# Whole transfers for the first three refills and the last two blocks of a weight ring

**Profiler page.** The page is one execution under the profiler, slowest core; times in us unless marked ns, Lnnn a source line. Parts: engine busy times, 40 slices in busy tenths (PEclk is TensorE's granted clock), DMA queues, the critical chain, the costliest instruction groups (busy, mean ns, idle before and its releaser), DMA issues.

```text
span 1647.9 us, 23231 instructions
## 1 busy us (share of the span) xinstructions
PE 1609.4 (98%) x9692; PEld 1012.5 (61%) x9699; DVE 786.8 (48%) x1321; ACT 337.4 (20%) x563; POOL 144.4 (9%) x140
## 2 busy tenths in 40 slices
PE   8999999999999999989999999999999999999998
PEld 6876686555544555457887887888655554455554
DVE  4899845334333333435553354555533433334343
ACT  4225542101010101033222222232210101010112
POOL 0030001111110111000000000000111111011100
PEclk9999999999999999999999999999999999999999
DMA  8212148999999999984222132126799999999995
GB/s 311 103 52 103 43 181 345 423 422 422 421 424 424 424 423 423 425 330 153 71 83 103 52 103 101 53 103 253 299 422 424 421 421 423 425 422 423 423 424 230
DMA packets 67852, 474.94 MB, mean 288 GB/s; under 512 B 8720, under 2 KB 21056, under 8 KB 41760
## 3 DMA queue, kind: packets, MB, share of 16 engines
q1 hardware_dynamic: 58528, 455.10, 67.6%
q10 hardware_dynamic: 3072, 10.18, 1.6%
q0 software_dynamic: 6144, 8.13, 1.4%
HBM read 475.75 MB, written 6.29 MB: 293 GB/s over the span
## 4 chain that ended last, share of the span: by engine, by line
PE 84%; DMA 7%; DVE 6%; ACT 2%; issue 1%; DVEq 0%; SPq 0%; ACTq 0%
PE psum L960 26%; PE psum L992 12%; PE psum L872 10%; PE psum L874 10%; PE psum L873 10%; PE psum L1106 7%; DMA in_uT<-in_expert_w_up 2%; DMA in_pair<-in_expert_w_up 2%; DVE xs L1896 2%; PE psum L974 2%; DMA raw<-in_odd_w_in 2%; PE psum L983 1%; DVE w_lo L697 1%; PE psum L1324 1%; PE psum L1005 1%
## 5 line engine op out<-in xcount | busy, mean ns | idle before, releaser
L2264 DVE TENSOR_TENSOR h<-h,psum 128x512 f32<-128x512 f32 x240 | 154.2, 684 | 226.3 <-PE psum L1106 226.3
L2514 POOL DMA_INDIRECT x_e<-xs_dram,quarter_of x128 | 128.2, 1002 | 1330.8 <-DVE quarter_of L2198 659.7
L697 DVE TENSOR_TENSOR w_lo<-raw,w_hi 128x2048 fp32r<-128x2048 f32 x46 | 105.4, 2291 | 171.8 <-ACT w_hi L691 171.8
L691 ACT ACTIVATE w_hi<-raw 128x2048 fp32r<-128x2048 f32 x46 | 88.1, 1915 | 305.0 <-PE psum L874 303.9
L992 PE MATMUL psum<-raw,hidT 128*64 128x512 f32 x640 | 145.3, 596 | 0.1
L872 PE MATMUL psum<-w_hi,uT_hi 128*128 128x512 f32 x352 | 139.6, 397 | 3.4 <-DVE h L2388 1.4
L2243 DVE SCALAR_TENSOR_TENSOR y_lo<-psum,rt,y_hi 128x512 fp32r<-128x512 f32 x66 | 49.2, 748 | 193.0 <-ACT y_hi L1666 193.0
L874 PE MATMUL psum<-w_lo,uT_hi 128*128 128x512 f32 x352 | 137.8, 391 | 0.0
L873 PE MATMUL psum<-w_hi,uT_lo 128*128 128x512 f32 x352 | 137.7, 391 | 0.0
L1666 ACT ACTIVATE y_hi<-psum,rt 128x512 fp32r<-128x512 f32 x62 | 42.6, 687 | 388.0 <-PE psum L1106 289.1
L1106 PE MATMUL psum<-y_hi,to_token 64*128 64x512 f32 (+1 forms) x464 | 106.6, 445 | 6.6 <-DVE y_lo L2243 6.6
(11 more groups left out here) (276 smaller groups left out, 2442.8 us busy)
## 6 DMA issues: line engine op xcount, KB each, us to landing
raw<-in_expert_w_down SPq DMA_DIRECT2D x38, 2048.0 KB, 30.8
raw<-in_expert_w_up SPq DMA_DIRECT2D x20, 2048.0 KB, 30.2
free_b<-in_expert_w_gate SPq DMA_DIRECT2D x20, 2048.0 KB, 29.7
in_pair<-in_expert_w_down SPq DMA_DIRECT2D x20, 2048.0 KB, 30.3
in_pair<-in_expert_w_up SPq DMA_DIRECT2D x20, 2048.0 KB, 30.4
in_uT<-in_expert_w_up SPq DMA_DIRECT2D x20, 2048.0 KB, 29.9
xs<-in_expert_w_gate SPq DMA_DIRECT2D x20, 2048.0 KB, 28.3
free_a<-in_expert_w_gate SPq DMA_DIRECT2D x18, 2048.0 KB, 30.3
```

The lines of the kernel that those rows point to most:

```text
L691: nc.scalar.activation(part(w_hi[half]), half_of(n, half, by_columns), ACT.Copy).then_inc(hi_ok[half], 1)
L697: nc.vector.tensor_tensor(part(w_lo[half]), half_of(n, half, by_columns), part(w_hi[half]).bitcast(F32), ALU.subtract).then_inc(lo_ok[half ...
L2264: ins = V.tensor_tensor(dst, dst, psum[:, SUM_BANKS[half]], ALU.add)
L2514: G.indirect_dma_start(x_e[:, b, s], None, xs_quarters, bass.IndirectOffsetOnAxis(ap=quarter_of[:, s, e:e + 1], axis=0), bounds_check=4 * ...
```

**Timings so far.**

| what | value |
|---|---|
| median of 3 runs | 1651.03 us (1650.68 to 1652.24) |
| the profiled execution | 1649.66 us, span 1647.9 us |
| PE busy | 1609.4 us, 98% |
| DVE busy | 786.8 us, 48% |
| DMA | 474.94 MB, mean 288 GB/s |
| q1, 16 engines' share | 67.6% |

**Computes.**

```python
def expert_block(args):
    xblk, e = args
    hid = jax.nn.silu(xblk @ w_gate[e]) * (xblk @ w_up[e])
    return hid @ w_down[e]
...
h = h + hierarchical_moe(rms_norm(h, ffn_norm[layer]), router_w1[layer], router_b1[layer],
                         router_w2[layer], router_b2[layer], expert_w_gate[layer],
                         expert_w_up[layer], expert_w_down[layer])
```

**Modification.** The tuple that names the blocks sent in halves becomes empty. Every block is then one transfer of 2 MB, issued when TensorE has used the whole of the block that it replaces, and TensorE waits once for the whole of it.

```diff
-IN_HALVES = (RING, RING + 1, RING + 2, len(BLOCKS) - 2, len(BLOCKS) - 1)
+IN_HALVES = ()
```

**Predicted.** The prediction took the expert stages to be bound by a full DMA stream at 424 GB/s, with TensorE's lead just used up. It summed 1651.0 + 4.7 + 0.8 - 0.5 = 1656.0 us, range 1651.5 to 1658.8 us.

**After the run.** New time over old: 1.0032, so close to no change.

| | us |
|---|---|
| before, median of 8 runs | 1650.72 |
| after, median of 8 runs | 1655.58 |
| ratio, 95% interval | 1.0032 [1.0023, 1.0042] |
| profiled execution after | 1655.32, span 1653.5 |

The change makes the kernel slower by 4.9 us by the medians, 5.3 us by the ratio (0.0032 x 1650.7) and 5.6 us by the two profiled spans. One execution in eight of either kernel was some 40 us longer (1689.9 and 1694.6 us); the ratios leave such runs out, the medians do not.

A forecast was written before the change was run, and what follows sets the result against it.

The forecast's parts named there:

- The main term: Start of each layer's expert stage: first refill, block 9, leaves 2.34 us later, delaying the stream; 4.7 us for both layers.
- the term for the end of each layer: Layer end: TensorE waits for whole blocks 94 and 95, not first halves; 0.8 us for both layers, an estimate.
- the third, for larger packets: Five blocks of each layer: larger packets may stream a little better; 0.5 us taken back for both layers, a guess.
- the forecast's reason for the idle stretch: Ahead of each layer's first refill: the ring is full when TensorE begins, so the DMA engines stand idle; no separate size.
- the whole delay of 2.35 us passes through: Expert stages: the lead is just used up, so a later stream ends later by nearly its delay, put at 2.34 us per layer.
- Blocks 10 and 11 cost nothing: Refills after block 9: they come into a queue that already has work, so their later issue adds no time.
- the forecast's rival: Ten halves of a layer: 8 KB packets lose more than the early start's 2.3 us; 1649 us, no chance of its own.

**Why the prediction was right.**

The forecast was 1656.0 us, slower, from three terms on top of the time before; measured were 1655.58 us. The direction and the main cause were right. The main term was a little too large, the term for the end of each layer too small, and the third, for larger packets, is too small to be told from the noise.

**The main cause: the first refill of each layer leaves later, into a DMA queue that is empty, ahead of a stream with no slack.** TensorE starts with eight blocks of weights in the ring of nine; until the buffer of the first is released and the first refill, block 9, goes into it, the DMA engines are idle (share 0.00, 0 GB/s from 1175 to 1180 us after). Before, the first half of the first refill left after half of the first product; now the whole one leaves when the product is done, 2.35 us later. From there the DMA engines are full for some 450 us at 423 GB/s, and near the end of each layer TensorE has used up its lead and waits for a block (1.1 and 0.9 us before). The time from the first product to that block grew by 2.31 and 1.90 us. With block 9 alone back in halves and all else as changed, both distances returned to within 0.15 us of those before, and the kernel took 1651.35 us, 4.2 us less than the changed one. With the first refill held back 3.6 us more in each layer it took 1661.4 us, 5.8 us more.

**The ring was not full,** though, and the forecast's reason for the idle stretch, that it is, holds only in part. Block 8 was still to come: its buffer had been read for the last time at 264.3 us in the changed kernel, and block 8 went out at 271.54 us, because the fixed order of issue puts it behind block 9. So the queue stood empty by that order, with 2 MB (4.95 us of transfer at 424 GB/s) that could have gone. With block 8 ahead of block 9 the later issue might have cost little or nothing; no run has the order exchanged.

The stream ran at 423 GB/s over 350 us both before and after, with the DMA engines' share at 1.01: it did not win back what it lost at its start.

The Trainium skill, DMA: Bandwidth & Descriptors, section "Where 436 GB/s comes from", puts the ceiling of the 16 ports at 435 GB/s. The trace agrees, with 423 GB/s over 350 us. The same section gives about 358 GB/s per core as the bound for loads from HBM; the 423 GB/s of this one core lie above that, and the measurement decides.

**The size of that term** was given as 2.34 us per layer, 4.7 us together; measured were 2.3 and 1.9 us, 4.2 us. The step that was too large is that the whole delay of 2.35 us passes through: in the second layer 0.45 us of it did not, and the cause of that stays open. With the first refill held back 3.6 us more, 86 and 76% of the further delay passed through, and there the DMA engines had other work in the stretch that was otherwise idle (28 and 76 GB/s in the four microseconds up to the refill); in the changed kernel itself they moved 4 and 0 GB/s.

**Blocks 10 and 11 cost nothing**, the forecast said, as they come into a queue that has work. That held: with only block 9 in halves the distances were 422.3 and 421.7 us, against 422.2 and 421.7 us with all five in halves.

**The last two blocks** were put at 0.8 us for both layers, as an estimate between nothing and half a transfer each; this term was too small. TensorE now waits 1.15 and 1.13 us for the whole of block 94, an up block, and starts on it 1.34 and 1.29 us later against block 88; block 95 shows no wait. About 1 us of the first layer's part is given back, because before the change the next layer's first weights landed last there, at 728.2 us, and the next stage waited for them and not for TensorE. With the last two blocks alone put back in halves the kernel took 1654.14 us: 1.4 us less than with all blocks whole.

**The packets** were credited with 0.5 us, a guess, for a better stream with packets of 16 KB. The runs neither show nor rule out a gain of this size: with all five blocks in halves of 8 KB per row, but issued and waited for at the moments of the whole ones, the kernel took 1655.98 us, 0.4 us over the changed kernel and inside the spread of the runs (1655.29 to 1657.14 us). They do rule out the forecast's rival, that small packets lose more than the early start wins: the distances to block 88 moved by +0.14 and -0.17 us.

The Trainium skill, DMA: Bandwidth & Descriptors, section "Why small descriptors are slow (HBM only)", charges about three cycles of 32 bytes per packet on the path inside a DMA engine. By it, an estimate, 8 KB (256 beats) costs 0.6% more than 16 KB, 0.3 us over ten blocks. The run with the small packets and the late moments is in keeping with that, but can't resolve so little.

So the terms as measured are 4.2 us at the start and 1.4 us at the end, 5.6 us together, with nothing for packets. That is the difference of the two profiled spans (1653.5 - 1647.9), which hold besides +0.5 us ahead of the first expert stage and -0.7 us behind the last block 94 that no part of the change explains. The medians put the difference at 4.9 us; runs of one kernel spread by over 2 us, so that the forecast came within half a microsecond is partly luck: a start put 0.5 us too high and an end put 0.6 us too low nearly cancel.

**What to carry to other kernels.**

Where the queue is empty when the consumer starts, and the stream behind it is saturated to the end, the first refill's moment of issue shifts the whole stream. Look for the idle stretch of the DMA engines just ahead of a saturated one. First see whether a transfer whose buffer is already free stands behind the one that waits (here block 8, free 7 us before its issue; not tried), and then split the transfer that ends the stretch, that one alone. In this kernel splitting paid where the queue was empty ahead of the transfer (4.2 us) and where TensorE waited for the last blocks (1.4 us); behind a queue that had work it brought nothing (422.3 against 422.2 us to block 88). Before counting a wait at the end of a stage as a loss, see what starts the next stage: where that is another transfer, part of the wait is free.

**What the runs showed that was not expected.**

- A delay of a saturated stream did not pass through in full: 2.35 us gave 2.3 and 1.9 us, a further 3.62 us gave 3.1 and 2.8 us.
- Of the two last blocks, sent whole, only the first is waited for: block 94 by 1.1 us in both layers, block 95 not at all. Summing products and a transpose stand between them, so that from one product's start to the next it is 6.5 and 5.9 us (727.06 - 720.58 and 1634.41 - 1628.53), against 4.95 us for a block's transfer.
- Packets of half the size, 1,440 more of them, left the time to block 88 as it was within 0.2 us in each layer.
- The first refill goes out ahead of block 8, whose buffer was free 7 us earlier, and the DMA engines stand idle meanwhile.
